# A decoder step on one core: a different order of work at the program's beginning, and a last norm that stays token-major

**Trace summary.** The page is one execution under the profiler, slowest core; times in us unless marked ns, Lnnn a source line. Parts: engine busy times, 40 slices in busy tenths (PEclk is TensorE's granted clock), DMA queues, the critical chain, the costliest instruction groups (busy, mean ns, idle before and its releaser), DMA issues.

```text
span 1869.6 us, 29845 instructions
## 1 busy us (share of the span) xinstructions
PE 1743.7 (93%) x12302; PEld 1595.1 (85%) x12302; DVE 927.0 (50%) x1497; ACT 667.6 (36%) x929; POOL 114.8 (6%) x220
## 2 busy tenths in 40 slices
PE   7999999977899799999999999997779988999997
PEld 6999999745789589999999999985468876999997
DVE  5545354534564464553464544554545533645534
ACT  3432233333253243333243332423423432433323
POOL 0000100000000000001100001000000000000010
PEclk9999999988799999999999999998979998999998
DMA  7433464588136633433434434538742564334342
GB/s 244 149 143 131 145 221 151 175 311 318 71 137 202 256 150 135 157 134 133 165 130 139 154 124 150 223 130 299 301 196 102 187 225 192 110 142 157 127 142 75
DMA packets 62898, 319.40 MB, mean 171 GB/s; under 512 B 8922, under 2 KB 11354, under 8 KB 37706
## 3 DMA queue, kind: packets, MB, share of 16 engines
q0 software_dynamic: 31104, 205.53, 31.0%
q1 hardware_dynamic: 31690, 112.36, 16.1%
HBM read 307.08 MB, written 10.79 MB: 170 GB/s over the span
## 4 chain that ended last, share of the span: by engine, by line
PE 84%; DVE 6%; DMA 5%; ACT 3%; issue 1%; SPq 1%; DVEq 0%; ACTq 0%
PE ps L578 21%; PE ps L580 21%; PE ps L579 21%; PE ps L545 4%; PE ps L694 2%; PE ps L696 2%; PE ps L695 2%; DMA ring<-in_wkv 2%; PE ps L881 1%; DMA ring<-in_ckv 1%; DVE bn L1413 1%; PE ps L908 1%; PE ps L692 1%; PE ps L691 1%; DMA cache<-in_ckv 1%
## 5 line engine op out<-in xcount | busy, mean ns | idle before, releaser
L578 PE MATMUL ps<-x_high,w_high 128*128 128x320 f32 x1408 | 437.3, 311 | 1.6 <-DVE w_low L1358 1.6
L579 PE MATMUL ps<-x_low,w_high 128*128 128x320 f32 x1408 | 436.2, 310 | 0.0
L580 PE MATMUL ps<-x_high,w_low 128*128 128x320 f32 x1408 | 436.1, 310 | 0.0
L1069 ACT ACTIVATE w_high<-ring 128x2048 fp32r<-128x2048 f32 (+1 forms) x152 | 256.8, 1691 | 469.9 <-PE ps L580 468.8
L1358 DVE TENSOR_TENSOR w_low<-ring,w_high 128x2048 fp32r<-128x2048 f32 (+1 forms) x152 | 305.7, 2011 | 140.2 <-ACT w_high L1069 140.0
L578 PEld LDWEIGHTS ps<-x_high,w_high 128*128 128x128 f32 x1408 | 265.4, 188 | 3.6 <-DVE w_low L1358 2.6
L579 PEld LDWEIGHTS ps<-x_low,w_high 128*128 128x128 f32 x1408 | 265.3, 188 | 0.0
L580 PEld LDWEIGHTS ps<-x_high,w_low 128*128 128x128 f32 x1408 | 265.3, 188 | 0.0
L514 POOL DMA_DIRECT2D ring<-in_w x216 | 114.6, 531 | 1718.1 <-PE ps L580 1233.7
L578 PE MATMUL ps<-h_high,w_high 128*128 128x320 f32 x704 | 219.9, 312 | 0.0
L580 PE MATMUL ps<-h_high,w_low 128*128 128x320 f32 x704 | 217.5, 309 | 0.0
(11 more groups left out here) (287 smaller groups left out, 2440.9 us busy)
## 6 DMA issues: line engine op xcount, KB each, us to landing
ring<-in_w POOLq DMA_DIRECT2D x152, 1024.0 KB, 5.1
ring<-in_w POOLq DMA_DIRECT2D x64, 704.0 KB, 4.2
cache<-in_dkv SPq DMA_DIRECT2D x64, 256.0 KB, 6.1
ring<-in_dkv SPq DMA_DIRECT2D x64, 256.0 KB, 4.2
cache<-in_ckv SPq DMA_DIRECT2D x8, 2048.0 KB, 10.5
ring<-in_ckv SPq DMA_DIRECT2D x8, 2048.0 KB, 7.8
cache<-in_wkv SPq DMA_DIRECT2D x8, 1536.0 KB, 9.0
ring<-in_wkv SPq DMA_DIRECT2D x8, 1536.0 KB, 7.9
```

The source lines that it names most:

```text
L578: mm(out, wh, xh, start=first, stop=False)
L579: mm(out, wh, xl, start=False, stop=False)
L580: return mm(out, wl, xh, start=False, stop=last)
L1069: fn(w_high[:, pos % 2, 0:n], ring[:, pos % RING, 0:n], ACT.Copy).then_inc(hi_w.sem, 1)
```

**Starting point.**

| | us |
|---|---|
| time, median of 3 runs (1858.62 to 1867.44) | 1863.59 |
| the profiled execution's span | 1869.6 |
| TensorE busy in it | 1743.7 (93%) |
| VectorE busy | 927.0 (50%) |
| ScalarE busy | 667.6 (36%) |
| x landed, ScalarE's first table load begins | 7.29 |
| x_high made (2.34), ends | 10.92 |
| bias products on TensorE (L552, 4.46) | 10.14 to 14.60 |
| second slot landed, its split begins | 13.87 |
| bias rows on VectorE (L1304, 1.48) | 16.10 to 17.58 |
| lambdas and parameters on VectorE (L1310 to L1770) | 20.68 to 23.60 |
| chunk 0's last product ends, its gate begins | 25.97, 26.17 |
| last product of the last down projection ends | 1852.10 |
| statistics and factors of the last norm | 1853.27 to 1855.37 |
| transposes back (24, L545, 7.35) | 1856.56 to 1863.91 |

**Reference program.**

```python
x = ffn_sublayer(x, ffn1_in[l], ffn1_out[l], ln_g[l, 0], ln_b[l, 0])
...
x = mixer_merge(x, o_a, ag, o_b, o_c, lam_init, diff_subln_g[l], w_out[l], ln_g[l, 1], ln_b[l, 1])
...
x = cross_sublayer(x, mk, mv, w_xq[l], w_xo[l], ln_g[l, 2], ln_b[l, 2])
x = ffn_sublayer(x, ffn2_in[l], ffn2_out[l], ln_g[l, 3], ln_b[l, 3])
```

**Modification.** At the beginning, x comes in four transfers of two feature blocks, and each is rounded as it lands; a small ScalarE copy that only needs constants runs ahead of them. TensorE multiplies zeros six times (128 x 512, float32) while nothing has landed. The first slot is split in two halves, each with its own signal, and the bias products and bias rows come after chunk 0 on TensorE and after slot 1's split on VectorE. At the end, the last norm's values are not transposed back: ScalarE, VectorE and GpSimd apply the normalisation, gain and shift in `tok`, with gain and shift rows loaded into the place of `bias_pro`, and each group of tokens is stored by itself. The host no longer transposes x.

```diff
+            for pair in range(4):
+                sp.dma_start(xT[:, 2 * pair:2 * pair + 2, :], a["x"][:, 2 * pair:2 * pair + 2, :]).then_inc(x_in[pair], 16)
-            sp.dma_start(xT[:], a["x"]).then_inc(x_in, 16)
...
-            sp.wait_ge(x_act.sem, x_act.upto(L - 1, 16))
-            sp.wait_ge(x_dve.sem, x_dve.upto(L - 1, 16))
-            sp.dma_start(o["x"], xT[:]).then_inc(out_x, 16)
+            sp.dma_start(ln_rows, bass.AP(a["ln_last"].tensor, 0, [[0, P], [1, 2 * D]])).then_inc(ln_in, 16)
+            for g in range(3):
+                sp.wait_ge(y_dve, g + 1)
+                if g == 2:
+                    sp.wait_ge(y_pool, 2)
+                w = min(P, T - P * g)
+                sp.dma_start(o["x"][P * g:P * g + w, :], tok[0:w, g, :]).then_inc(out_x, 16)
...
+            pool.wait_ge(ln_in, 16)
+            pool.wait_ge(y_act, 1)
+            nc.gpsimd.tensor_tensor(tok[0:NS, 2, 0:768], tok[0:NS, 2, 0:768], ln_rows[0:NS, 0:768], ALU.mult).then_inc(y_pool, 1)
+            pool.wait_ge(y_pool, 1)
+            nc.gpsimd.tensor_tensor(tok[0:NS, 2, 0:768], tok[0:NS, 2, 0:768], ln_rows[0:NS, D:D + 768], ALU.add)\
+                .then_inc(y_pool, 1)
...
+            pe.wait_ge(zeros_set, 1)
+            zeros = qd[:, :, :, :].rearrange("p a b c -> p (a b c)")
+            for _ in range(6):
+                mm(ps[:, 7, :], zeros[:, 0:P], zeros, start=True, stop=True)
...
                     for j in range(RING):
-                        chunk(j, 0)
+                        chunk(j, 0, l == 0 and u == 0 and j == 0)
+                        if l == 0 and u == 0 and j == 0:
+                            bias_rows()
...
-                back_to_features(3)
+                if l + 1 < L:
+                    back_to_features(3)
...
-            fn(x_high, xT[:], ACT.Copy).then_inc(hi_x.sem, 4)
+            act.wait_ge(zeros_set, 2)
+            fn(small[:, 50:51], small[:, 49:50], ACT.Copy)
+            for pair in range(4):
+                act.wait_ge(x_in[pair], 16)
+                fn(x_high[:, 2 * pair:2 * pair + 2, :], xT[:, 2 * pair:2 * pair + 2, :], ACT.Copy).then_inc(hi_x.sem, 1)
...
-                    high_weights(l, 0, 0)
+                    act.wait_ge(w_ready[0].sem, 16)
+                    fn(w_high[:, 0, 0:1024], ring[:, 0, 0:1024], ACT.Copy).then_inc(hi_gate, 1)
+                    fn(w_high[:, 0, 1024:2048], ring[:, 0, 1024:2048], ACT.Copy).then_inc(hi_w.sem, 1)
...
+                    if last_norm:
+                        for g in (2, 1):
+                            w = min(P, T - P * g)
+                            fn(tok[0:w, g, :], banks(2 + 2 * g, 0, w, D), ACT.Identity, bias=lnst[0:w, g, 2:3],
+                               scale=lnst[0:w, g, 1:2]).then_inc(y_act, 1)
+                        return
...
+                def tokens_out():
+
+                    dve.wait_ge(ln_in, 16)
+                    gain, shift = ln_rows[:, 0:D], ln_rows[:, D:2 * D]
+                    own_step(V.scalar_tensor_tensor(tok[:, 0, :], banks(2, 0, P, D), mean_var[:, 0, 0:1], gain,
+                                                    ALU.subtract, ALU.mult))
+                    V.scalar_tensor_tensor(tok[:, 0, :], tok[:, 0, :], lnst[:, 0, 1:2], shift, ALU.mult, ALU.add)\
+                        .then_inc(y_dve, 1)
+                    for g, c0 in ((1, 0), (2, 768)):
+                        w = min(P, T - P * g)
+                        dve.wait_ge(y_act, 2)
+                        own_step(V.tensor_tensor(tok[0:w, g, c0:D], tok[0:w, g, c0:D], gain[0:w, c0:D], ALU.mult))
+                        V.tensor_tensor(tok[0:w, g, c0:D], tok[0:w, g, c0:D], shift[0:w, c0:D], ALU.add).then_inc(y_dve, 1)
...
-                    low_weights(l, 0, 0)
-                    bias_rows()
+                    dve.wait_ge(hi_gate, 1)
+                    V.tensor_tensor(w_low[:, 0, 0:1024], ring[:, 0, 0:1024], w_high[:, 0, 0:1024].bitcast(F32), ALU.subtract)\
+                        .then_inc(lo_gate, 1)
+                    dve.wait_ge(hi_w.sem, 1)
+                    V.tensor_tensor(w_low[:, 0, 1024:2048], ring[:, 0, 1024:2048], w_high[:, 0, 1024:2048].bitcast(F32),
+                                    ALU.subtract).then_inc(lo_w.sem, 1)
                 low_weights(l, 0, 1)
                 if l == 0:
+                    bias_rows()
                     lambdas()
```

More of the change, by code:

```diff
@@ L230, in build @@
         rows = nc.alloc_sbuf_tensor_at("bias_scratch", [P, 3 * NU + 8], F32, offset=bias_at)
+        ln_rows = bias_pro[:, :, :].rearrange("p a b -> p (a b)")
         onehot = rows[0:NBUCKET, 0:NU]
@@ L252, in build @@
         bias_in = sem("bias_in")
-        x_in = sem("x_in")
+        x_in = [sem(f"x_in{i}") for i in range(4)]
+        zeros_set = sem("zeros_set")
+        hi_gate, lo_gate = sem("hi_gate"), sem("lo_gate")
+        ln_in = sem("ln_in")
+        y_act, y_dve, y_pool = sem("y_act"), sem("y_dve"), sem("y_pool")
         small_in = sem("small_in")
@@ L503, in _ @@
             sp.wait_ge(out_st.sem, out_st.upto(L - 1, 32))
-            sp.wait_ge(out_x, 16)
+            sp.wait_ge(out_x, 48)
         @block.gpsimd
@@ L547, in _, with bias_rows @@
             pe.sem_inc(w_used.sem, RING)
[L548 to L553, removed]
+            pe.wait_ge(zeros_set, 1)
+            zeros = qd[:, :, :, :].rearrange("p a b c -> p (a b c)")
+            for _ in range(6):
+                mm(ps[:, 7, :], zeros[:, 0:P], zeros, start=True, stop=True)
+            def bias_rows():
+                pe.wait_ge(bias_in, 16 * len(BIAS))
+                for i in range(3):
+                    w = min(512, NU - 512 * i)
+                    last = mm(ps[0:NH, 4 + i, 0:w], rel, onehot[:, 512 * i:512 * i + w], start=True, stop=True)
+                last.then_inc(set_pe, 1)
             def prompt_bias():
@@ L586, in ffn_in, with chunk @@
                 def ffn_in(u):
-                    def chunk(j, i):
-                        pe.wait_ge(lo_w.sem, lo_w.upto(l, FFN_SLOTS * u + j + 1) + i)
+                    def chunk(j, i, begin=False):
+                        if begin:
+                            pe.wait_ge(lo_gate, 1)
+                        else:
+                            pe.wait_ge(lo_w.sem, lo_w.upto(l, FFN_SLOTS * u + j + 1) + i)
                         pe.wait_ge(gate_done.sem, gate_done.upto(l, NF * u + j - 1) + i)
                         for half, done in ((0, a_psum), (1, w_used)):
+                            if begin and half:
+                                pe.wait_ge(lo_w.sem, lo_w.upto(0, 1))
                             for k in range(KD):
@@ L717, in back_to_features @@
                 def back_to_features(u):
-                    if u < 3 or l < L - 1:
-                        for _ in range(12):
-                            mm(ps[:, 0, 0:P], ident[:], ident[:], start=True, stop=True)
+                    for _ in range(12):
+                        mm(ps[:, 0, 0:P], ident[:], ident[:], start=True, stop=True)
                     for m in range(KD):
@@ L1056, in _ @@
             act.sem_inc(x_act.sem, 1)
-            act.wait_ge(x_in, 16)
-            fn(x_high, xT[:], ACT.Copy).then_inc(hi_x.sem, 4)
+            act.wait_ge(zeros_set, 2)
[3 more added lines that the diff above has]
+                fn(x_high[:, 2 * pair:2 * pair + 2, :], xT[:, 2 * pair:2 * pair + 2, :], ACT.Copy).then_inc(hi_x.sem, 1)
             for l in range(L):
@@ L1131, in norm @@
                     act.wait_ge(var_done.sem, var_done.upto(l, u + 1))
-                    fn(lnst[:, :, 1], lnst[:, :, 0], ACT.Sqrt, scale=ALPHA ** 2).then_inc(sd_done.sem, 1)
+                    last_norm = u == 3 and l + 1 == L
+                    fn(lnst[:, :, 1], lnst[:, :, 0], ACT.Sqrt, scale=1.0 if last_norm else ALPHA ** 2).then_inc(sd_done.sem, 1)
                     if u == 1:
@@ L1292, in _ @@
             V.memset(xl_pad[:, KD * T:KD * T + 64].bitcast(F32), 0.0)
-            V.memset(qd[:], 0.0)
+            V.memset(qd[:], 0.0).then_inc(zeros_set, 1)
             V.memset(qw[:], 0.0)
-            V.memset(small[:], 1.0)
+            V.memset(small[:], 1.0).then_inc(zeros_set, 1)
             V.memset(lnst[:], 1.0)
@@ L1439, in norm @@
                         low_half(H_MK + 2)
+                    if u == 3 and l + 1 == L:
+                        tokens_out()
+                        return
                     for g, i in ((0, 0), (0, 1), (2, 1)):
@@ L1900 @@
     ln = [x[k].reshape(L, 4, KD, P).transpose(3, 0, 1, 2).reshape(P, L, 32) for k in ("ln_g", "ln_b")]
+    a["ln_last"] = np.stack([x["ln_g"][L - 1, 3], x["ln_b"][L - 1, 3]])
     a["ln"] = np.concatenate([ln[0], np.zeros_like(ln[0]), ln[1], np.zeros_like(ln[1])], 2)
@@ L1948 @@
     ins["brow"] = nc.dram_tensor("bias_rows", [NH, NU], F32, kind="Internal").ap()
-    shapes = {"x": [P, KD, T], "fm": [L, P, 2, 2 * T], "tm": [L, P, 3, 512], "s_pro": [L, 64, 512],
+    shapes = {"x": [T, D], "fm": [L, P, 2, 2 * T], "tm": [L, P, 3, 512], "s_pro": [L, 64, 512],
```

(2 more changed lines are left out.)

**Effect.** New time over old: 1.0063, so slower.

The changed kernel takes 1880.79 us in the median of 7 runs (1867.66 to 1882.58), the kernel before 1863.31 us (1856.79 to 1867.44). The ratio is 1.0063, with a 95% interval of 1.0038 to 1.0088: slower by some 11.7 us (0.0063 x 1863.31), where 6.6 us faster was forecast. The medians lie further apart (17.5 us), because four of the changed kernel's seven runs took 1880.79 to 1882.58 us and three 1867.66 to 1874.66; the text goes by the ratio.

The account below looks back on a forecast made before the run. TensorE was taken to bound the kernel (93% busy), the change acting on the two ends where it waits. Sum: 1863.6 - 1.2 (beginning) - 5.5 (end) = 1856.9; predicted 1857.0 us, range 1850.5 to 1863.0.

Parts of the forecast that it names:

- Chunk 2 was forecast to start at 31.8 us: Beginning: after bias rows, SiLU and slot 2's split, chunk 2 starts at 31.8 against 33.0 us before, 1.2 us won.
- The first product near 12.1 us, from the weight slot's landing alone: Beginning: slot 0 landed by 10.8 us at the latest (estimate 10.0), its half split lets TensorE start near 12.1, not 16.24.
- The zeros give the fast pace, so that chunk 0 takes 7.0 us: Beginning, TensorE: if zeros bring the fast pace forward, chunk 0 takes 7.0 us instead of 9.7 and ends at 19.1.
- The bias products behind chunk 0 delay the SiLU and leave TensorE idle for 3.5 us: Beginning: bias products end near 21.3, SiLU's coefficients come at 25.7 instead of 23.6 us; TensorE idles 3.5 us.
- the forecast's counter-case: Whole kernel: the strongest way to slower, at 1866 us; slower by over 0.5% had chance 0.05.
- The last store's issue 6 us after the factors: End: from 1855.28, three token groups with VectorE passes of 1.2 us, last issue near 1861.3 against 1864.64 before.
- The program ends when the last store has landed: End: the last store, a fifth of the old, takes some 2.5 us; end near 1864, 5.5 us won.
- The forecast's way to slower: Idle 3.5 us drops TensorE's clock, zeros bring nothing, GpSimd slows VectorE: 1866 us; slower by over 0.5% 0.05.

**Why the prediction was wrong.**

The forecast was 1857 us, 6.6 us faster; measured were 11.7 us more (ratio 1.0063, 1.0038 to 1.0088). The main cause is the beginning: chunk 3's SiLU, behind which chunks follow each other in 7.04 us in both kernels, came 9.0 us later (52.80 instead of 43.77 us), because x landed late and because the bias products behind chunk 0 held up the first SiLU. The end, from the last norm's factors on, became 1.7 us longer. Chunk 2 was forecast to start at 31.8 us, 1.2 sooner than before, and started at 39.26: the first product was 5.4 us later than forecast, chunk 0 and the bias products took 2.1 longer, and the slow products behind chunk 2's start cost some 2.8 more.

- **The first product near 12.1 us, from the weight slot's landing alone: this step failed.** It took for granted that x, in four transfers, would be there no later than in one. It was there at 14.47 us instead of 7.29. Its rows had become packets of 2,560 bytes that share the DMA engines with weight packets of 8,192, packet against packet; the last 0.37 MB lasted to 14 us. Slot 0's split (the rounding of the first weight slot) comes behind x on ScalarE, so the first product came at 17.46. With x put back alone into one transfer it came at 13.29, and chunk 3 came 5.6 us earlier. It was not 12.1 even so: slot 0 had landed at 10.92, not at the 10.0 of the estimate.
- **The zeros give the fast pace, so that chunk 0 takes 7.0 us: failed with it.** They ended at 10.2 us, TensorE then idled for 7.28 us, and at 18 to 20 us the granted clock was 0.50: 9 products in 2 us. With x whole and the bias products made right behind the zeros, only 0.71 us stayed idle, and TensorE kept the full clock from the first product on, up to 172 us. So here the zeros helped when real work followed them closely.
- **The bias products behind chunk 0 delay the SiLU and leave TensorE idle for 3.5 us: right.** The line from the bias products' end to chunk 2 was reckoned as 10.5 us (21.3 to 31.8), and measured 10.5 (28.75 to 39.26); the idle time was 3.27 us. But the idle time's second price was left to the forecast's counter-case, where it belonged in the sum: the clock fell to its lower level, and 26 products were made in 6 us where the kernel before made 43, some 2.5 us. With the bias products and rows put back alone, chunk 3 came 6.5 us earlier, though the first product came 1.6 us later.
- **The last store's issue 6 us after the factors: mis-sized.** VectorE's passes were priced at 1.2 us; beside GpSimd they took 2.82 and 2.71, and the issue came 8.8 us after the factors. Without GpSimd they took 1.22, and the issue came 7.3 us after the factors. The Trainium skill, "SBUF — State Buffer", section "Terms", says that VectorE and GpSimd take turns on one pair of ports, each for a whole instruction; the trace agrees: both of VectorE's passes end 1.09 us after GpSimd's, and GpSimd's 1.65 us after VectorE's.
- **The program ends when the last store has landed: this step failed.** The store landed at 1868.9, 3.0 us after its issue (2.7 were left for it, 1861.3 to 1864), but the program ended at 1873.0, with GpSimd's closing drain, a term that the forecast did not have. Of the 7.3 us by which the end missed its forecast (15.9 us from the factors on instead of 8.6), the drain makes 4.1, the late issue 2.9 and the landing 0.3. That drain ends 8.7 us after GpSimd's last operation: before as after, and also when that operation was a product of 64 x 2 values, which made the program close 4.3 us later than the same end without it.

The forecast's way to slower named three of these events (the clock after the idle time, zeros without effect, GpSimd slowing VectorE) and priced them at 1866 us; the late x and the closing drain stood nowhere in it.

The two causes at the beginning add up: both put back, chunk 3 came 12.2 us earlier than after and 3.2 us earlier than before. So the rest of the change (halved slot, zeros, early table load) does gain at the beginning, taken together; no run tells its parts apart. The token-major end without GpSimd gains too: 10.7 us from the factors to the program's end, against 14.2 before and 15.9 after. With all three put right the ratio was 0.9993 (0.9977 to 1.0009): the slowdown is gone, but the timed runs show 1.3 of the 6.7 us that the two marks promise. A lower granted clock in those runs (mean 0.9665, against 0.9693 before) is worth an estimated 4.3 us of the difference; why it was lower stays open.

**What to carry to other kernels.**

When a first transfer is cut into pieces, look at the size of its packets and at those of each queue that runs beside it: the piece that arrives last can come later than the whole did. Before work is moved behind the first product, follow what waits for its result down to the next product, and price an idle TensorE twice, for the wait and for the slower products behind it. An engine that has long been done can close the program if it is given a last small job: find out how long its closing instruction takes.

**What the runs showed of the hardware.**

GpSimd's closing drain ends 8.7 us after its last operation, be it a DMA issue (8.7), a product of 64 x 768 (8.75) or of 64 x 2 (8.7). TensorE's granted clock fell to its lower level after idle times of 3.2 us and more in these beginnings, and did not after 1.96 us; it also fell where TensorE did not wait, near 172 and 178 us in two runs. VectorE and GpSimd hold each other up both ways: beside each other, each of VectorE's passes ends 1.09 us after GpSimd's and each of GpSimd's 1.65 us after VectorE's. A GpSimd product of 64 x 2 took 1.10 us beside a VectorE pass; no run has it alone.
